# First modulation columns in two halves of the features, and the first five weight units run together over the contraction

**Trace summary.** One profiled execution on the slowest core, in us unless ns is written; L12 is line 12 of the kernel. 1 busy time (PEld: TensorE's weight loads), 2 busy tenths in 40 slices (PEclk: granted clock), 3 DMA queues, 4 the chain that ended last, 5 costly groups with the idle time before them and its releaser, 6 DMA issues.

```text
span 1036.9 us, 12830 instructions; the slowest of 8 cores (1018.8 to 1036.9 us)
## 1 busy us (share of the span) xinstructions
PE 933.9 (90%) x4917; PEld 743.3 (72%) x4917; DVE 652.2 (63%) x1084; ACT 435.1 (42%) x736; POOL 139.6 (13%) x153
## 2 busy tenths in 40 slices
PE   4469999998989899999999999999997999679896
PEld 2145767887766687787888888888885797457775
DVE  3452553424668698787878775233789654489775
ACT  4332762323666454222123222222554645357663
POOL 3001110000000001111111111000039101143220
PEclk9579999998989999999999999999999999979989
DMA  8977552102011346676767774322233414769991
GB/s 257 300 212 236 181 172 82 42 21 102 21 32 41 93 142 183 203 226 218 223 212 217 220 222 118 95 82 82 64 122 120 165 41 162 238 220 305 306 305 45
DMA packets 153781, 164.10 MB, mean 158 GB/s; under 512 B 8577, under 2 KB 133698, under 8 KB 152442
## 3 DMA queue, kind: packets, MB, share of 16 engines
q1 hardware_dynamic: 142018, 114.33, 36.6%
q0 software_dynamic: 11552, 46.86, 13.5%
q10 hardware_dynamic: 152, 2.10, 0.6%
HBM read 160.63 MB, written 2.64 MB: 157 GB/s over the span
## 4 chain that ended last, share of the span: by engine, by line
PE 58%; DVE 15%; DMA 9%; SPq 7%; ACT 7%; issue 4%; DVEq 0%; ACTq 0%
PE bank L1093 34%; PE bank L1055 7%; SPq L763 6%; DVE w_lo L2106 4%; PE bank L1561 3%; DMA raw<-in_odd_w_out 3%; ACT w_hi L1623 2%; DMA raw<-in_ffn_w_gu 2%; DVE late_acc L2133 2%; PE bank L1341 1%; PE bank L1582 1%; DMA late_raw<-in_w_mod 1%; PE bank L1361 1%; PE bank L1209 1%; DMA raw<-in_even_w_out 1%
## 5 line engine op out<-in xcount | busy, mean ns | idle before, releaser
L2106 DVE TENSOR_TENSOR w_lo<-raw,w_hi 128x1024 fp32r<-128x1024 f32 (+2 forms) x191 | 238.2, 1274 | 99.6 <-ACT w_hi L1623 99.4
L1623 ACT ACTIVATE w_hi<-raw 128x1024 fp32r<-128x1024 f32 (+2 forms) x206 | 199.9, 1008 | 106.1 <-DMA raw<-in_ffn_w_gu 85.6
L1093 PE MATMUL bank<-hs_hi,w_hi 128*128 128x512 f32 x432 | 172.4, 399 | 12.1 <-ACT z_b L1677 9.0
L1093 PE MATMUL bank<-hs_lo,w_hi 128*128 128x512 f32 x432 | 169.3, 392 | 0.0
L1093 PE MATMUL bank<-hs_hi,w_lo 128*128 128x512 f32 x432 | 169.1, 391 | 0.0
L1093 PEld LDWEIGHTS bank<-hs_hi,w_hi 128*128 128x128 f32 x432 | 81.6, 189 | 36.0 <-DVE w_lo L2106 10.1
L1055 PE MATMUL bank<-w_hi,hs_hi 128*128 128x256 f32 x320 | 97.4, 304 | 0.4 <-DVE w_lo L2106 0.3
L1093 PEld LDWEIGHTS bank<-hs_hi,w_lo 128*128 128x128 f32 x432 | 81.7, 189 | 17.4
L1093 PEld LDWEIGHTS bank<-hs_lo,w_hi 128*128 128x128 f32 x432 | 81.7, 189 | 15.8
L1055 PE MATMUL bank<-w_lo,hs_hi 128*128 128x256 f32 x320 | 91.3, 285 | 0.0
L1055 PE MATMUL bank<-w_hi,hs_lo 128*128 128x256 f32 x320 | 91.1, 285 | 0.0
(11 more groups left out here) (394 smaller groups left out, 1601.3 us busy)
## 6 DMA issues: line engine op xcount, KB each, us to landing
late_raw<-in_w_mod POOLq DMA_DIRECT2D x56, 512.0 KB, 5.1
raw<-in_ffn_w_gu SPq DMA_DIRECT2D x88, 256.0 KB, 4.1
raw<-in_ffn_w_gu SPq DMA_DIRECT2D x22, 1024.0 KB, 12.0
half_raw<-in_w_mod POOLq DMA_DIRECT2D x16, 768.0 KB, 5.6
raw<-in_ffn_w_down SPq DMA_DIRECT2D x22, 512.0 KB, 10.0
wide<-in_w_mod SPq DMA_DIRECT2D x8, 1024.0 KB, 18.6
raw<-in_ffn_w_down SPq DMA_DIRECT2D x32, 256.0 KB, 4.3
raw<-in_even_w_in SPq DMA_DIRECT2D x24, 256.0 KB, 6.9
```

What stands on the lines that cost most here:

```text
L1093: last = mm(pair(u.pair), wk[a], operand(o, k), start=(k == 0 and n == 0), stop=(k == u.ks - 1 and n == 2))
L1623: fn(hi, r, ACT.Copy).then_inc(hi_ready, 1)
L2106: v.tensor_tensor(lo, r, hi.bitcast(F32), ALU.subtract).then_inc(lo_ready, 1)
```

**Timings so far.**

| what | value |
|---|---|
| time, median of 3 runs | 1046.6 us (1036.35 to 1051.04) |
| span of the profiled execution (its time) | 1036.9 us, slowest of 8 cores (1018.8 to 1036.9) |
| TensorE, VectorE, ScalarE, GpSimd busy | 933.9, 652.2, 435.1, 139.6 us |
| moved by DMA | 164.10 MB, mean 158 GB/s |
| `wide` loads | 8 of 1024 KB |
| `half_raw` loads | 16 of 768 KB |

**Reference program.**

```python
def modulate(h, shift, scale):
    return h * (1.0 + scale[:, None, :]) + shift[:, None, :]

def trunk(x, c, w_mod, b_mod, norm1_g, ...):
    for i in range(DEPTH):
        mod = jax.nn.silu(c) @ w_mod[i] + b_mod[i]
        sh1, sc1, g1, sh2, sc2, g2 = jnp.split(mod, 6, axis=-1)
        h = modulate(rmsnorm(x, norm1_g[i]), sh1, sc1)
        if i % 2 == 0:
            ...
            mix = even_mixer(h, even_w_in[j], ...)
        ...

def even_mixer(h, w_in, ...):
    z = h @ w_in
    aq, ak, av, bq, bk, bv, bg, blr = split_cols(z, EVEN_IN_SIZES)
    ...
    lg_f = heads(jax.nn.log_sigmoid(lr_f @ gk_w_f.astype(jnp.float32) + gk_b_f.astype(jnp.float32)) / B_GATE_NORM, B_K_DIM)
```

**Patch.** The `wide` loads come in two halves of the features: first the columns of features 0 to 511 of all eight contraction tiles, later those of 512 to 1023. The copy, turn, bias and gain are done for each half. The raw weights of `bqk0` also come in halves, over the contraction. `start_units` runs the five units together, first over tiles 0 to 3, with the modulation products of the second half among them, then over tiles 4 to 7, each unit in a bank of its own. The store of `x` moves from ScalarE's queue to SyncE's, behind the second columns; the masks and `bv0` come behind it, and the first `half_raw` loads wait for it. The `half_raw` uses at `bqk0` move to later units, and the making of `bands` on VectorE moves into and behind the norm.

```diff
--- before.py
+++ after.py
@@ -208,8 +208,8 @@
         late_raw = [at(f"late_raw{b}", Z + (60 + 4 * b) * KB, [P, MOD_KS, MOD_BLOCK]) for b in range(2)]
         late_acc = [at(f"late_acc{b}", Z + (74 + 2 * b) * KB, [P, MOD_BLOCK]) for b in range(2)]
         turned_acc = at("turned_acc", Z + 72 * KB, [P, MOD_BLOCK])
-        mod_row = at("mod_row", Z + 70 * KB, [P, MOD_BLOCK])
-        wide = [at(f"wide{k}", (H, H + 8 * KB, W + 4 * SLOT * 4, Z, Z + 8 * KB, Z + 16 * KB, Z + 49 * KB, Z + 60 * KB)[k],
+        mod_row = at("mod_row", Z + 45 * KB, [P, MOD_BLOCK])
+        wide = [at(f"wide{k}", (R + 4 * SLOT * 4, R + 6 * SLOT * 4, W + 4 * SLOT * 4, Z, Z + 8 * KB, Z + 16 * KB, Z + 49 * KB, Z + 60 * KB)[k],
                    [P, MOD_FIRST]) for k in range(KD)]
         FOLD = region(512 + 256 + 384)
         fold = at("fold", FOLD, [P, P])
...
@@ -401,9 +406,11 @@
                 if base == "outa" and u.n == KD - 1:
                     u.pair = 2
                 features = u.pair + 1
+                u.out = START_BANKS.get((u.name, u.n), 2 * u.pair + 1)
             u.free, u.before = [], []
             for m in range(groups_of[u.kind]):
-                keys = (u.banks[m],) if u.kind in ("token", "wide") else (2 * u.pair, 2 * u.pair + 1)
+                keys = ((u.banks[m],) if u.kind in ("token", "wide") else
+                        (u.out,) if (u.name, u.n) in START_BANKS else (2 * u.pair, 2 * u.pair + 1))
                 u.before.append(sorted({bank_user[key] for key in keys if key in bank_user}))
                 taken[by] += 1
                 u.free.append((by, taken[by]))
@@ -433,6 +440,13 @@
                 slot_user[s] = u.i
             loads[u.first] += 32
             u.loaded = loads[u.first]
+            if u.name == "bqk0":
+                u.piece0, u.rest = u.n, [("dve", u.n + 1), ("dve", 4 + 1 + u.n + 1)]
+                continue
+            if u.name == "lowrank0":
+                u.piece0, u.rest = 4, [("dve", 4 + 1)]
+                pieces = rests["dve"] = 2 * 4 + 1
+                continue
             u.piece0 = pieces
             pieces += max(1, u.slots)
 
@@ -445,6 +459,10 @@
         hidden_before = {(0, k): FG_FIRST[k] for k in range(FG)}
 
         MEANS_AFTER, ROWS_AFTER = 1, 2
+
+        HALF_DONE = KD + 1
+        FIRST_DONE = 2 * HALF_DONE
+        HALVES = 2
         BEFORE_ODD, ALL_NORMED = 2 * KD, KD
 
         h_before = {(l, i): KD * (2 * l + i) for l in range(DEPTH) for i in range(2)}
@@ -508,8 +526,8 @@
         halves_at = {}
         half_plan = [("use", m) for m in range(KD)] + [("turn", 0)] + [("use", KD + m) for m in range(KD)] + [("turn", 1)]
         half_places = [(name, n, slot) for name, n, slots in (
-            ("bqk0", 2, (0, 1)), ("bqk0", 3, (0, 1)), ("lowrank0", 0, (0, 1)), ("bv0", 0, (1, 3, 5, 7)), ("bv0", 1, (1, 3, 5, 7)),
-            ("aq0", 0, (0, 1)), ("aq0", 1, (1,)), ("aq0", 2, (0,))) for slot in slots]
+            ("lowrank0", 0, (0, 1)), ("bv0", 0, (1, 3, 5, 7)), ("bv0", 1, (1, 3, 5, 7)),
+            ("aq0", 0, (0, 1)), ("aq0", 1, (0, 1)), ("aq0", 2, (0, 1)), ("aq0", 3, (0, 1))) for slot in slots]
         for (name, n, slot), step in zip(half_places, half_plan, strict=True):
             halves_at[phase[name][n].i, slot] = step
         more = [u.i for l, g in ((0, 0), (0, 1)) for u in phase[f"gu{l}{g}"] + phase[f"down{l}{g}"]][1:]
@@ -799,16 +817,40 @@
             for m in range(2):
                 sp.dma_start(x_rows[:, 2 * m:2 * m + 2, :], w["x"][m * HALF:(m + 1) * HALF, :].rearrange("(t p) d -> p t d", p=P)
                              ).then_inc(x_loaded[m], 16)
+            def first_mod_columns(a, k):
+
+                if a:
+                    sp.wait_ge(wide_loaded[k], 16)
+                src = w["w_mod"][0, k * P:(k + 1) * P, 0:MOD_FIRST].rearrange("p (s h c) -> p s h c", s=2, h=2)[:, :, a, :]
+                sp.dma_start(wide[k][:, a * D:(a + 1) * D].rearrange("p (s c) -> p s c", s=2), src).then_inc(wide_loaded[k], 16)
+
+            def bqk_halves(h):
+
+                src = rows(w["even_w_in"][0])
+                for u in phase["bqk0"]:
+                    c = 1536 + u.n * P
+                    k = slice(h * KD // 2, (h + 1) * KD // 2)
+                    dst = slot_of(raw, u).rearrange("p (k c) -> p k c", k=KD)[:, k, :]
+                    if h:
+                        sp.wait_ge(raw_loaded[u.first], 16)
+                    sp.dma_start(dst, src[:, k, c:c + P]).then_inc(raw_loaded[u.first], 16)
+
             for k in range(KD):
-                sp.dma_start(wide[k][:], w["w_mod"][0, k * P:(k + 1) * P, 0:MOD_FIRST]).then_inc(wide_loaded[k], 16)
+                first_mod_columns(0, k)
 
                 for dst, src in consts[3 * k:3 * k + 3]:
                     sp.dma_start(dst, src).then_inc(consts_loaded, 16)
-                for dst, src in masks if k == len(consts) // 3 else ():
-                    sp.dma_start(dst, src).then_inc(masks_loaded, 16)
             src = rows(w["even_w_in"][0])
-            columns("bqk0", src, 1536)
+            bqk_halves(0)
             columns("lowrank0", src, 3072, NARROW_E)
+            for k in range(KD):
+                first_mod_columns(1, k)
+            bqk_halves(1)
+            sp.wait_ge(tr_free, KD)
+            sp.dma_start(x_kept, x[:].rearrange("p k t -> p (k t)")).then_inc(x_spilled, 16)
+            for dst, src_mask in masks:
+                sp.dma_start(dst, src_mask).then_inc(masks_loaded, 16)
+            sp.wait_ge(mod_full, HALF_DONE + 2)
             columns("bv0", src, 2048)
             columns("aq0", src, 0)
             columns("ak0", src, 512)
@@ -890,7 +932,8 @@
                     src = rows(w["w_mod"][l])[:, part * MOD_KS:(part + 1) * MOD_KS, c:c + MOD_BLOCK]
                     pool.dma_start(late_raw[m % 2][:], src).then_inc(mod_loaded[m % 2], 16)
 
-            pool.wait_ge(mod_full, KD)
+            pool.wait_ge(mod_full, HALF_DONE + KD)
+            pool.wait_ge(x_spilled, 16)
             half_loads()
             pool.wait_ge(half_used, 2 * KD)
             nc.gpsimd.memset(fold[:], 0.0).then_inc(fold_ready, 1)
...
@@ -989,25 +1032,28 @@
                 for by, count in u.before[m]:
                     pe.wait_ge(free[by], count)
 
-            def modulate_first(k):
-
-                pe.wait_ge(wide_loaded[k], 16)
+            def modulate_first(a, k):
+
+
+                if a and k == 0:
+                    pe.wait_ge(row_taken, 1)
+                pe.wait_ge(wide_loaded[k], 16 * (a + 1))
                 for c in range(4):
-                    last = mm(bank[4][32 * c:32 * c + 32, :], c_pad[:, k, :], wide[k][:, c * MOD_BLOCK:(c + 1) * MOD_BLOCK],
+                    last = mm(bank[4][32 * c:32 * c + 32, 0:UNIT], c_pad[:, k, :], wide[k][:, a * D + c * UNIT:a * D + (c + 1) * UNIT],
                               start=(k == 0), stop=(k == KD - 1))
                 last.then_inc(mod_full, 1)
 
-            def turn_rows():
-
-                pe.wait_ge(row_taken, 1)
-                for m in range(MOD_BLOCK // P):
+            def turn_rows(a):
+
+                pe.wait_ge(row_taken, a + 1)
+                for m in range(2 * a, 2 * a + 2):
                     last = transpose(bank[5][:, m * P:(m + 1) * P], mod_row[:, m * P:(m + 1) * P], ident[:])
                 last.then_inc(mod_full, 1)
 
             def sum_mods(b):
 
                 pe.wait_ge(acc_step, KD * (b + 1))
-                pe.wait_ge(mod_ready, b + 3)
+                pe.wait_ge(mod_ready, HALVES + b + 2)
                 pe.wait_ge(fold_ready, 5)
                 pe.wait_ge(sums_ready, b + 1)
                 mm(fold_bank(b), fold[:], block_sums[:, b % 2, :], start=True, stop=True
...
@@ -1140,6 +1186,27 @@
                     if k == ROWS_AFTER:
                         norm_rows(n)
 
+            def start_units(h):
+
+
+                us = phase["bqk0"] + phase["lowrank0"]
+                for k in range(h * KD // 2, (h + 1) * KD // 2):
+                    pe.wait_ge(h_ready, k + 1)
+                    for u in us:
+                        if k % (KD // 2) == 0 and (h == 0 or u.name == "bqk0"):
+                            weights_split(u, h)
+                        if k == 0 and u.name == "lowrank0":
+                            pe.wait_ge(cols_done, 1)
+                        width = P if u.name == "bqk0" else NARROW_E
+                        wk = [slot_of(wt, u)[:, k * width:(k + 1) * width] for wt in (w_hi, w_lo)]
+                        for n, (a, o) in enumerate(((0, 0), (0, 1), (1, 0))):
+                            last = mm(out_of(u)[0:width, :], wk[a], (h_hi, h_lo)[o][:, k, :],
+                                      start=(k == 0 and n == 0), stop=(k == KD - 1 and n == 2))
+                        if k == KD - 1:
+                            last.then_inc(group_full, 1)
+                    for j in ((0, 1), (2, 3, 4), (5, 6, 7), ())[k] if h == 0 else ():
+                        modulate_first(1, j)
+
             def after(u):
 
```

(132 more changed lines are left out.)

9 lines of the change are left out of this document (3 added, 6 removed).

**Forecast.** Up to 97 us the kernel was taken as bound by loads and an order of waits, with TensorE idle in between. bv0 26 us earlier, minus 3 for moved uses and 1 for ScalarE, gave 22: 1046.6 to 1024.6 us, range 1010 to 1039.

**Effect.** Change in run time: -1.0%.

The changed kernel takes 1030.17 us (median of 4 runs) against 1042.14 us before (4 runs). The ratio is 0.9896, 95% interval 0.9856 to 0.9936: faster by 1.0%, so by about 11 us. (The 1046.6 us of the table before are the median of three of these runs; the fourth took 1037.69 us and lowers the median by 4.5 us.) One run of the changed kernel, of 1121.85 us, had one die at a clock of 0.80 to 0.82 and is left out of the ratio. The profiled execution has a span of 1028.5 us on its slowest core (core 1); the eight cores run from 1012.7 to 1028.5 us, mean 1020.5, against a mean of 1029.0 before.

A forecast was written before the change was run, and what follows sets the result against it.

The forecast's parts named there:

- The front: Start to the five units' end: first product near 33 us, first half until 51, gap about 3, all products by 69.
- Time won stays won from 97 us on: After 97 us: TensorE works nearly without a break, so time won before was expected to stay won.
- Five banks of their own remove the 9.0 us: Before bv0: separate banks end TensorE's 9.0 us stand while ScalarE, which empties banks, waits for weights; bv0 starts near 71.
- the row at 96.83 us: Profile row for the start of bv0's token products before the change; from it bv0 was forecast 26 us earlier, near 71.
- the 9.61 us: Before bv0: read by the forecast as the length of ScalarE's wait for the bv0 weights, ahead of emptying the banks.
- I take the queues to keep their pace: half_raw loads: they start later, but the queues were assumed to keep pace; no cost entered the sum.
- The way to the other side: Behind the second columns: bunched stores, bv0 and half_raw loads fill transfers, waits give the won time back: 1070 us; slower 0.05.
- the four that moved behind the start of `bv0`: After bv0's start: four modulation uses move behind that point and cost 3 us back.

**Why the prediction was right in direction and twice too large in size.**

The forecast was 1024.6 us, 22 us less, in a range of 1010 to 1039. The time fell by 12 us, to 1030.17 us, ratio 0.9896 (0.9856 to 0.9936), which is about 11 us. That the forecast time is only 5.6 us off is in part luck: it was counted from 1046.6 us, and the median before is 1042.14 us with one run more.

In short: TensorE finished the first five units 23.9 us sooner, and 18.0 us of that were lost again before the first state product at 155 us. There TensorE waits for copies and splits of ScalarE that stand behind weight loads, in a stretch in which the DMA engines are now full; the largest part of the loss that a run shows, 7.5 us, are the transfers of the `half_raw` columns. (Starts are means over the eight cores of one execution each; the first state product is the first one that reads `z_bv` and `kd_tok`, behind `aq0`.)

**The front: right.** Forecast: first product of the units at 33 us, first half done by 51, a gap of 3, all 120 products done by 69. Measured on the slowest core: 30.2, 50.5, 2.85 us, and 69; over the eight cores 69.0 in the mean, 23.9 us earlier than before.

**Time won stays won from 97 us on, as TensorE is at work there nearly without a break: wrong up to 155 us, right behind it.** The lead was 18.3 us when `bv0` started (94.0 us before), 11.2 at the start of `aq0` and 5.9 at the first state product, where the forecast had 22. Behind that it stayed: 6.9 us at the attention, 7.0 at the feed-forward, 8.5 at the end. Why it grew a little there is not known.

**"Five banks of their own remove the 9.0 us": wrong.** The wait was ScalarE's, not the banks'. ScalarE still makes the weight splits of `bv0` and `aq0` ahead of the copies, and these loads were not in. The wait came back ahead of the first `bv0` tile, 5.8 us on the slowest core, with 1.7 us more for `low`; over the eight cores the wait for `z_b` only fell from 7.5 to 4.8 us. So `bv0` started at 75.7 us in the mean, and not at 71; the lead was 18.3 us, where the forecast had 26. Part of this difference is the base: the row at 96.83 us was of a late core, and the mean of the eight is 94.0. One row was also misread: the 9.61 us are what one weight load took from leaving to landing, while ScalarE itself waited for such loads 4.4 us there, behind 8.1 us for the low-rank weights.

**"I take the queues to keep their pace": wrong, and the main cause.** This term stood in the sum with nothing. The change takes nearly no bytes away ahead of `bv0` and `aq0`, but TensorE now asks for them some 18 us sooner. The ring slots of the first four units come free together, between 66 and 69 us, so the weights of `aq0`, the last of `bv0` and the `half_raw` loads all meet between 60 and 84 us, where the DMA engines are 96% full at 287 GB/s on the slowest core (94% in the mean of the eight, 63% before). With `half_raw` loads of a quarter of the size the stretch from the end of the five units to the first state product fell from 86.0 to 78.1 us in the changed kernel, but only from 68.0 to 67.6 in the kernel before. So of the 18.0 us that this stretch takes more after the change (86.0 - 68.0), these transfers, or three quarters of their bytes, make 7.5 (7.9 - 0.4). This is the largest part that is shown. Some of it only changed its place: in the kernel before the same loads cost 3.2 us ahead of this stretch, so the lead at the state product is 4.2 us larger with small loads, 10.1 in place of 5.9. In the whole time the same pair of runs does not show it: the change has ratio 0.987 with the small loads and 0.990 with the full ones, within their uncertainty. The way to the other side that the forecast named, full transfers for which `bv0` and the `half_raw` uses wait, is thus what happened, but it took back 18.0 us of 23.9, and not all with some on top (1070 us).

**The 18.0 us by what TensorE did.** In this stretch TensorE waited 2.7 us before and 11.6 after the change, and it was at work 65.4 us before and 74.4 after. Of the 9.0 us more work, five modulation uses that the kernel before had ahead of the end of the five units make 5 x 0.78 = 3.9 us (the forecast counted the four that moved behind the start of `bv0`, 3 us, and these came). The other 5.1 us are the same products taking longer: the eight token tiles of `bv0` together took 25.0 us before and 28.1 after, 3.13 each from first start to last end at the full clock and up to 5.5 at the low one. The Trainium skill, "TensorE: Matmul & The Clock Gate", section "HAM oscillation — how this bites in real kernels", says that idle gaps between bursts of matmuls bring TensorE back to its low clock in mid-kernel. The trace agrees: on the slowest core, after TensorE had stood for 5.8 us and again for 1.7 us, the first two tiles ran nearly whole at a granted clock of 0.50 (1.2 of 2.4 GHz), and the stretch of 84 to 100 us had 0.79 (0.73 to 1.00 over the cores), where the kernel before had 1.00. With the small loads the stretch had 5.7 us of waits (2.3 in the kernel before with small loads) and 72.4 us of work (65.3), so the 7.5 us of the transfers are 5.6 us of waits and 1.9 us of low clock. What is left of the 18.0 are 3.9 us of uses moved, 3.4 us of waits and 3.2 us of low clock; what causes these last waits was not isolated.

**No repair was found in the order of ScalarE.** With its copies of the five banks ahead of the open splits, `bv0` started at 70.6 us as forecast, but the first gate step did not come sooner (92.25 us against 90.66 on core 0), since it stands behind splits that wait for the `aq0` loads; the state product came at 159.0 and the kernel was no faster (ratio 0.9935, interval 0.9898 to 0.9973). TensorE then waited 7.8 us for `half_raw` loads and 4.1 for VectorE's copy of `half_rows`, in place of 2.5 and 1.4. Running the second half unit by unit to free the slots sooner (0.9915), or dropping the wait of the `half_raw` loads for the store of `x` (0.9894), brought nothing either. The last `aq0` load landed at 84.0 us in the changed kernel and at 84.8, 82.9 and 83.4 in these three; only with the small `half_raw` loads did it come clearly sooner, at 78.9.

**What to carry to other kernels.**

When compute at the start of a kernel is moved forward, list what the next stage loads and when its buffers come free, and add up the bytes to that moment; a stage whose loads were in because it started late will wait for them once it starts early. A wait that names a bank or a copy belongs to what the copying engine does before it: here separate banks did not remove it (7.5 us became 4.8), and moving the copies ahead only showed the next waits, for `half_raw` and `half_rows`. And a wait of TensorE can cost more than its length: here the 11.6 us of waits came with 5.1 us more for the same products, as part of them ran at the low clock.

**What the runs showed of the hardware that was not expected.**

The store of `x` (2 MB) took 14.4 us on core 1, and around it the DMA engines moved little: 113 GB/s from 52 to 60 us, with the loads of `bv0` outstanding behind it in the same queue, which took 14 to 19 us to land. The kernel before had the store on ScalarE's queue, where it took as long (14.7 us), and moved 301 GB/s in the same 8 us:

```profile
52.00:60.00 8.00, 8.00 (x29) 6.48 (x28) 7.43 (x11) 1.56 (x2) 0.00 (x0) 0.78 0.96 301
```

Core 1 is the extreme: over the eight cores the means are 186 GB/s (113 to 271) and 269 (231 to 301). With the first `half_raw` loads not waiting for the store it was 225, so part of the difference is that less was asked for. That the queue is the reason for the rest was not tried.
